# The input x in one transfer ahead of the second weight entry, and its squares one step sooner

### Which function is being tuned?

```python
def _rms_norm(x, g):
    xf = x.astype(jnp.float32)
    y = xf * lax.rsqrt(jnp.mean(xf * xf, axis=-1, keepdims=True) + NORM_EPS)
    return (y * g.astype(jnp.float32)).astype(x.dtype)
...
    mod = silu_c @ w_ada[l] + b_ada[l]                 # shifts, scales, gates
    u_ctx = _modulate(_rms_norm(ctx, norm1_g[l]), sh1c, sc1c)
    ...
    u = _modulate(_rms_norm(x, norm1_g[l]), sh1, sc1)
    mix, _, _ = _mixer(u, rows, h0_f, h0_b, w_in[l], ...)
    x = x + g1 * mix
    x = x + g2 * _swiglu(_modulate(_rms_norm(x, norm2_g[l]), sh2, sc2), w_ffn_in[l], w_ffn_out[l])
```

### Which lines change?

x comes in a single transfer, rows of 48 KB instead of 24 KB, issued before entry 1. The squares stand at steps 1 to 4 instead of 2 to 5, their sum and the root at step 5 instead of 6, and the normed tiles begin at step 6 instead of 7 (16 tiles spread up to the end of the 32 entries in both). The issue of the constants stays before entry 2.

```diff
-SQUARE_STEPS = {2 + q: range(PT * q, PT * q + PT) for q in range(4)}
-SUM_STEP, ROOT_STEP, NORM_STEP = 6, 6, 7
-SPREAD_STEP, SILU_STEP = 6, 6
-X_STEPS = {2: 0, 3: 1}
-HALF = KT // 2
+SQUARE_STEPS = {1 + q: range(PT * q, PT * q + PT) for q in range(4)}
+SUM_STEP, NORM_STEP = 5, 6
+X_STEP = 1
...
-        x_landed = [sem(f"x_landed{s}") for s in range(2)]
+        x_landed = sem("x_landed")
...
-                if n in X_STEPS:
-                    q = X_STEPS[n]
-                    part = slice(HALF * q, HALF * q + HALF)
-                    sp.dma_start(x_all[:, part, :], x_all_in[:, part, :]).then_inc(x_landed[q], 16)
+                if n == X_STEP:
+                    sp.dma_start(x_all[:, :, :], x_all_in).then_inc(x_landed, 16)
...
-                    act.wait_ge(x_landed[k // HALF], 16)
+                    act.wait_ge(x_landed, 16)
...
-                    q = s - 2
-                    dve.wait_ge(x_landed[PT * q // HALF], 16)
+                    q = s - 1
+                    dve.wait_ge(x_landed, 16)
```

### What does the profiler show before the change?

How to read it: one execution, slowest core, us unless ns; L and a number is a source line. 1 busy time by engine, 2 the same in 40 slices (tenths; PEclk the granted TensorE clock), 3 DMA queues, 4 the chain that set the end, 5 groups by cost and what they waited for, 6 DMA issues and landing times.

```text
span 1066.8 us, 9848 instructions; the slowest of 8 cores (1060.0 to 1066.8 us)
## 1 busy us (share of the span) xinstructions
PE 837.3 (78%) x3778; PEld 405.8 (38%) x3778; DVE 379.0 (36%) x565; ACT 296.4 (28%) x468; POOL 0.2 (0%) x4
## 2 busy tenths in 40 slices
PE   2599979998897988797974788977767776766766
PEld 0245525665663645464521343322222222212222
DVE  2642267666896877766603112000000000000001
ACT  2521136345446655562644101100000000000000
POOL 0000000000000000000000000000000000000000
PEclk8799978877788998898998898998999999999999
DMA  9999999999999999999999999999999999999996
GB/s 294 335 340 346 332 340 340 335 337 334 319 344 331 339 329 343 315 333 346 327 342 339 344 340 333 339 340 337 342 342 336 333 341 342 335 338 338 340 329 221
DMA packets 53907, 355.15 MB, mean 333 GB/s; under 512 B 5988, under 2 KB 6629, under 8 KB 12773
## 3 DMA queue, kind: packets, MB, share of 16 engines
q1 hardware_dynamic: 52422, 352.17, 97.5%
q10 hardware_dynamic: 1440, 2.36, 0.7%
HBM read 353.98 MB, written 0.52 MB: 332 GB/s over the span
## 4 chain that ended last, share of the span: by engine, by line
DMA 63%; PE 20%; DVE 10%; issue 3%; ACT 2%; SPq 1%; DVEq 0%; ACTq 0%
DMA w_raw<-in_stream 36%; DMA late_raw<-in_stream 23%; PE bank L649 10%; DMA w_raw<-in_small 4%; DVE w_raw L1082 3%; PE bank L684 2%; PE bank L705 1%; PE bank L685 1%; PE bank L687 1%; PE bank L795 1%; DVE xcv_even L1179 1%; PE bank L726 1%; PE bank L783 1%; DVE w_lo L1074 1%; DVE lb L1190 1%
## 5 line engine op out<-in xcount | busy, mean ns | idle before, releaser
L1082 DVE SCALAR_TENSOR_TENSOR w_raw<-w_raw,c_row 128x2048 f32<-128x2048 f32 x64 | 145.4, 2286 | 68.4 <-DMA w_raw<-in_stream 68.3
L857 ACT ACTIVATE turned<-bank 128x512 f32<-128x512 f32 x66 | 39.4, 598 | 463.5 <-PE bank L649 389.9
L649 PE MATMUL bank<-late_raw,v_f 128*64 128x512 f32 x392 | 95.6, 612 | 43.7 <-DMA late_raw<-in_stream 30.9
L684 PE MATMUL bank<-u_hi,w_hi 128*128 128x512 f32 (+1 forms) x256 | 99.0, 387 | 32.6 <-DVE w_lo L1074 16.6
L649 PE MATMUL bank<-w_raw,own_u 128*64 128x512 f32 x424 | 110.4, 656 | 17.7 <-DMA w_raw<-in_stream 12.1
L649 PE MATMUL bank<-w_raw,v_f 128*64 128x512 f32 x312 | 78.5, 627 | 24.2 <-DMA w_raw<-in_stream 12.9
L1129 DVE TENSOR_TENSOR hid<-silu_f,bank 128x256 f32<-128x256 f32 x11 | 4.6, 422 | 258.2 <-PE bank L705 258.2
L649 PE MATMUL bank<-w_raw,c_cols 128*64 128x512 f32 x256 | 67.4, 663 | 29.9 <-DMA w_raw<-in_stream 29.9
L685 PE MATMUL bank<-u_lo,w_hi 128*128 128x512 f32 (+1 forms) x256 | 89.6, 369 | 0.0
L705 PEld LDWEIGHTS bank<-const,turned 128*128 128x128 f32 x512 | 64.8, 198 | 48.7 <-issue 48.3
L684 PEld LDWEIGHTS bank<-u_hi,w_hi 128*128 128x128 f32 x256 | 54.9, 214 | 61.8 <-DVE w_lo L1074 21.3
(11 more groups left out here) (188 smaller groups left out, 808.2 us busy)
## 6 DMA issues: line engine op xcount, KB each, us to landing
w_raw<-in_stream SPq DMA_DIRECT2D x225, 1024.0 KB, 12.1
late_raw<-in_stream SPq DMA_DIRECT2D x94, 1024.0 KB, 9.4
w_raw<-in_small SPq DMA_DIRECT2D x36, 256.0 KB, 13.7
x_all<-in_x_all SPq DMA_DIRECT2D x2, 3072.0 KB, 25.7
gate_w<-in_gate_weights ACTq DMA_DIRECT2D x8, 256.0 KB, 9.0
late_raw<-in_stream SPq DMA_DIRECT2D x1, 512.0 KB, 7.7
late_raw<-in_stream SPq DMA_DIRECT2D x2, 256.0 KB, 7.9
const<-in_const SPq DMA_DIRECT2D x1, 420.0 KB, 20.1
```

The lines of the kernel that those rows point to most:

```text
L649: ins = pe.matmul(bank[half, p % 2, :], rows, raw(entry, i * PW, PW), start=k < 2, stop=k >= last_k - 1)
L684: pe.matmul(bank[:, b, 0:z - a], high, u_hi[:, k, a:z], start=k == 0, stop=False)
L857: act.activation(turned[:, p % 2, :], bank[:, p % 2, :], ACT.Copy).then_inc(evacuated, 1)
L1082: dve.scalar_tensor_tensor(src, src, 1.0, c_row[:, :], ALU.mult, ALU.mult, accum_out=mod2[:, a - G1, t:t + 1]).then_inc(ada_v_done, 1)
```

### What were the times without the change?

| what | value |
| --- | --- |
| time, median of 3 runs | 1070.09 us (1067.79 to 1084.07) |
| the profiled execution: its own time, span of its slowest core | 1068.62 us, 1066.8 us |
| PE, DVE, ACT busy (share of the span) | 837.3 us (78%), 379.0 us (36%), 296.4 us (28%) |
| moved by DMA | 355.15 MB, mean 333 GB/s |
| chain that ended last | DMA 63%, PE 20%, DVE 10% |
| x_all transfers: count, KB each, median us from issue to landing | 2, 3072.0, 25.7 |

### What was expected?

The prediction took the kernel as bound by its input stream (DMA 98 to 100% busy); of 6.3 us lateness some 4 us remain, summed as 1070.1 + 4.4 = 1074.5 us, range 1068 to 1081.

### Did it help?

Run time went up by 1.5%.

| | before | changed |
| --- | --- | --- |
| time, median of 6 runs each | 1068.66 us (1067.45 to 1084.07) | 1085.57 us (1080.06 to 1095.51) |
| ratio, with 95% interval | | 1.0148 (1.0111 to 1.0185) |
| the profiled execution: own time, span of its slowest core | 1068.62 us, 1066.8 us | 1088.99 us, 1087.2 us |
| moved by DMA, mean | 355.15 MB, 333 GB/s | 355.15 MB, 327 GB/s |
| spans of the eight cores in it | 1060.0 to 1066.8 us | 1072.7 to 1087.2 us |

What follows compares the result with a forecast made beforehand.

Steps and rivals of the forecast that it cites:

- moving x pays nothing by itself: Input stream: DMA engines are 98 to 100% busy, so the move counts only if the ring of seven entries runs dry.
- the constants would arrive near 32.6 us: Load queue: 3.1 MB more ahead of the constants, 9.4 us at 334 GB/s, after 23.2 us before.
- the squares and the reduction would end near 54.5 us: VectorE: first sum starts near 35 us; tiles, copies and reduction end 4.4 us later than the 50.1 us before.
- the issued entries last until about 62 us: DMA: twelve entries issued with five used; with x and constants 19.7 MB, moved by about 62 us.
- the next slot comes free near 65 us: Ring of entries: TensorE frees the next slot near 65 us, so the DMA idles 3 to 5 us.
- this work ends the first stage 6.3 us later: TensorE: 4.4 us later plus one more entry behind the work, 1.9 us; some 4 us of 6.3 remain.
- over 2% slower would need a drained ring together with a lowered clock: Whole kernel: drained ring and lowered TensorE clock together; slower by over 2% was given 0.03.

### Why was the prediction wrong?

The kernel took 1085.57 us where 1074.5 us and at most 1081 us were forecast. The main cause of the slowdown: the ring of seven weight slots runs dry. Twelve entries are issued, they have landed by about 62 us, and TensorE frees the next slot only at 68.5 to 71.3 us, so the DMA, the bound of the kernel, stands still for 6 to 9 us on every core (from 65 to 70 us seven cores moved nothing, the eighth 10 GB/s). With the constants issued ahead of x, and the steps back where they were, x still in one transfer ahead of entry 1, the kernel took 1070.39 us, ratio 0.9996 to before. The hole and what follows from it are worth 11 to 13 us: three of the six executions took 1080.06 to 1082.14 us. The rest of the median comes from two cores that took longer than all others in the remaining three, told at the end.

Point by point:

- That moving x pays nothing by itself, since the DMA is full: right. With the transfer moved, the constants ahead of it and the steps as before, the ratio was 0.9996 (0.9960 to 1.0031); with the steps alone moved 0.9999 (0.9984 to 1.0014).
- That the constants would arrive near 32.6 us, behind 3.1 MB more: right, VectorE copied them at 33.3 us instead of 23.2. Both this delay and the earlier steps are needed for the whole loss: with the constants issued first, the rest as changed, the kernel took 1073.2 us (ratio 1.0019 to 1.0051), with the steps put back, the rest as changed, 1075.1 us (1.0025 to 1.0074). Which of the two counts for more these runs don't tell.
- That the squares and the reduction would end near 54.5 us: right, VectorE's reduction ran from 52.4 to 54.3 us.
- That the issued entries last until about 62 us: right. On a core at 344 GB/s the rate from 60 to 65 us fell to 188, which is 2.7 us of transfers.
- That the next slot comes free near 65 us, for a hole of 3 to 5 us: this step failed. It came free at 71.1 us on the slowest core. The forecast gives no working for the 65 us; the kernel before needs 10.2 us from the first matmul of the sum of squares (50.1 us) to the end of the entry behind it (60.3 us), and 54.5 plus 10.2 is 64.7. In the changed kernel the same work took 15.4 us (55.7 to 71.1 us), and it started 1.4 us after the end of the reduction, as the matmuls for the token sums just ahead of it were slow too. TensorE had been idle from 43.8 to 50.9 us, and its granted clock on this core was 0.50, which is the level of 1.2 GHz, from 48 to 70 us. Of its pieces the matmuls that spread a row of `c_row` over the partitions grew most, from 3.67 to 7.16 us. With 7 useless matmuls in that gap this work began at the same 50.9 us, its first sums took 1.12 us instead of 2.08, the slot came free at 66.4 us and the kernel took 1077.78 us, ratio 1.0062 (7 us over before, where the changed kernel was 11 to 13 us over it in its three lower executions). So the duration of this work, if the 65 us were reached in this way, was carried over from a place where the engine was busy to one where it comes out of an idle gap; 6.1 us of the slot's time were missing. The Trainium skill, in "TensorE: Matmul & The Clock Gate", Part 1, says that the idle engine's clock falls to 1.2 GHz and that activity releases it. The trace agrees on the fall, with 2.08 us against 1.12 us for the same two instructions. The release came only near 71 us, though TensorE had worked from 50.9 us on with one pause, of 1.4 us.
- That this work ends the first stage 6.3 us later and that only some 4 us of it stay in the time (the sum adds 4.4 us): this failed too. The matmuls of the core's own tokens, the first work of the next stage, began at 140.8 to 144.0 us before and at 151.0 to 153.3 us on the six cores with a full clock from 80 to 140 us, some 11 us later. The spans of these six cores are 7 to 16 us longer than before, 12.5 us on average, one profiled execution of each kernel compared. Nothing of the lateness was made up.
- That over 2% slower would need a drained ring together with a lowered clock: these two did come together, on all cores, and were given a chance of 3%. It was not over 2%, but 1.5%. The gap on TensorE could have been read from the forecast's own times: entry 4 lands near 40 us and is used 2 us later, and the first panel's bank is emptied by ScalarE only behind the squares of the last tiles, near 50 us.

The rest is in part open. In the profiled execution cores 2 and 3 had, beyond the hole that all share, a granted clock of 0.81 from 80 to 150 us with TensorE full, and lost DMA rate there (275 GB/s in 110 to 130 us on core 3, a core at 1.00 had 344). They began the next stage at 165.2 and 167.6 us, and ended at 1084.0 and 1087.2 us; the six cores without this ended at 1072.7 to 1078.8. A pair of cores that stands out in this way is also found in executions of the kernel before (1081.9 and 1085.7 us where the other six took 1058.6 to 1069.2), so the change is not needed for it. It came in three of six executions of the changed kernel and in 4 of 43 later ones of the kernel before; whether the change makes it more frequent, and what chooses the cores, was not tried.

### What carries over to other kernels?

In a kernel that is bound by a stream through a ring, ask of each block that stands in the consumer's order: when is it over, and when have the entries issued until then landed? Up to there moving it cost nothing and gained nothing here; beyond it the kernel paid at least the lateness. When a load is moved ahead in a queue, look for what was pushed behind it (here 420 KB of constants that a whole chain waits for), and price a block at the clock that the engine will have after the idle gap which the change makes, not at that of the old trace.

### What did the runs show of the hardware?

- Useless matmuls in an idle gap paid: 7 of them, 6.2 us of work, took the kernel from 1.0107 to 1.0126 of before (the three executions in which no two cores stood out from the rest) to 1.0062.
- The clock also fell without such a gap. In the kernel before, it went to 0.50 from 58 to 60 us during the matmuls that spread `c_row` and the entry behind them, and with the 7 useless matmuls to 0.50 from 60 to 66 us, each time with TensorE busy and one pause of 1.4 us just ahead of these matmuls. Why it fell there was not tried.
- The cost of the useless matmuls was not that of the entries' matmuls. Sixty-four columns of ones against 512 columns took 12.18 us for 28 instructions, 0.44 us each, where an entry's 8 instructions take 1.94 us, 0.24 us each. The entries' matmuls write alternately the first and the last 64 partitions of a bank, the extra ones always the first. That the alternating ones overlap was not tried by itself.
- A granted clock of 0.81, between the two levels, stood from 80 to 150 us on cores 2 and 3 of the profiled execution alone, while cores 0 and 1 of the same die had 1.00 from 80 to 140 us with the same work and TensorE as full. From 170 to 200 us all eight cores had 0.74 to 0.81. The Trainium skill, in "TensorE: Matmul & The Clock Gate", Part 1, tells of a peak-current limiter that takes a whole die to 13/16 (0.81) when three or more cores run dense matmuls. The value agrees; that it holds for the whole die does not, by the windows from 80 to 140 us.
- Rows of 48 KB instead of 24 KB made no difference: the single 6144 KB transfer landed 26.1 us after its issue, and with the constants ahead of it and the steps as before the time was that of before.
